# Splitting keys, queries and rotated products from their PSUM bank, and applying layer 1's norm after the transposes and projections

**Profiler page.** How to read it: one execution, slowest core, us unless ns; L and a number is a source line. 1 busy time by engine, 2 the same in 40 slices (tenths; PEclk the granted TensorE clock), 3 DMA queues, 4 the chain that set the end, 5 groups by cost and what they waited for, 6 DMA issues and landing times.

```text
span 464.9 us, 7186 instructions; the slowest of 8 cores (461.4 to 464.9 us)
## 1 busy us (share of the span) xinstructions
PE 393.8 (85%) x2650; PEld 366.1 (79%) x2650; DVE 314.7 (68%) x681; ACT 224.4 (48%) x415; POOL 181.5 (39%) x138
## 2 busy tenths in 40 slices
PE   0675999779998999996999999896879996878883
PEld 0675987769997999996889999896767786767772
DVE  4648935837775776665344775666875797889795
ACT  4614555146543346443325644344652756556743
POOL 0543546144002739304124400273390296554460
PEclk9979799999999999999999999999898999988898
DMA  7930040071103241004205202325970568521001
GB/s 226 322 105 1 1 151 31 29 229 62 47 3 124 91 152 49 19 3 179 92 0 182 87 6 82 74 79 165 234 252 1 189 230 307 181 91 67 27 0 45
DMA packets 15106, 48.95 MB, mean 105 GB/s; under 512 B 1744, under 2 KB 3792, under 8 KB 15072
## 3 DMA queue, kind: packets, MB, share of 16 engines
q1 hardware_dynamic: 14768, 48.31, 31.8%
q10 hardware_dynamic: 304, 0.19, 0.2%
HBM read 47.93 MB, written 0.56 MB: 104 GB/s over the span
## 4 chain that ended last, share of the span: by engine, by line
PE 54%; DVE 22%; DMA 8%; issue 7%; ACT 6%; SPq 1%; POOL 1%; DVEq 0%; ACTq 0%; POOLq 0%
PE J L686 37%; PE T L945 6%; PE S L993 4%; PE PV L1014 4%; DMA X<-in_x_own 4%; DVE KX L763 2%; DVE ssum L864 2%; DMA WVFRAW<-in_w_first 2%; DVE QD L783 1%; DMA BIAS_B<-cum_forget 1%; DVE rinv L1266 1%; PE PV L1026 1%; DVE W L630 1%; DVE hT L872 1%; DVE QD L777 1%
## 5 line engine op out<-in xcount | busy, mean ns | idle before, releaser
L630 POOL TENSOR_TENSOR W<-WRAW,W 128x1024 fp32r<-128x1024 f32 x45 | 112.4, 2515 | 126.6 <-ACT W L625 126.1
L686 PE MATMUL J<-W,hT 128*128 128x256 f32 x912 | 124.5, 291 | 1.5 <-DVE X L800 1.1
L686 PEld LDWEIGHTS J<-W,hT 128*128 128x128 f32 x912 | 116.0, 196 | 2.1 <-DVE X L800 1.3
L686 PE MATMUL J<-hT,W 128*128 128x512 f32 (+2 forms) x576 | 103.5, 340 | 0.0
L686 PEld LDWEIGHTS J<-hT,W 128*128 128x128 f32 x576 | 92.8, 196 | 7.6
L950 ACT ACTIVATE PT<-T 128x512 fp32r<-128x512 f32 (+1 forms) x72 | 33.7, 512 | 68.3 <-PE T L945 68.3
L625 ACT ACTIVATE W<-WRAW 128x1024 fp32r<-128x1024 f32 x48 | 49.1, 1051 | 0.4
L719 ACT ACTIVATE KX<-KT 64x512 fp32r<-64x512 f32 (+1 forms) x32 | 18.0, 563 | 54.8 <-DVE KT L759 54.6
L954 DVE TENSOR_TENSOR PT<-T,PT 128x512 fp32r<-128x512 f32 (+1 forms) x72 | 39.0, 579 | 6.8 <-ACT PT L950 6.5
L763 DVE TENSOR_TENSOR KX<-KT,KX 64x512 fp32r<-64x512 f32 (+1 forms) x32 | 28.5, 890 | 19.5 <-ACT KX L719 19.3
L686 PE MATMUL J<-WR,yT 128*128 128x512 f32 x144 | 39.3, 420 | 0.3 <-DVE yT L954 0.3
(11 more groups left out here) (143 smaller groups left out, 545.5 us busy)
## 6 DMA issues: line engine op xcount, KB each, us to landing
WRAW<-in_w_in SPq DMA_DIRECT2D x48, 512.0 KB, 5.2
WRRAW<-in_w_out SPq DMA_DIRECT2D x16, 512.0 KB, 4.9
xt<-in_xt SPq DMA_DIRECT2D x8, 512.0 KB, 15.7
BIAS_B<-cum_forget SPq DMA_DIRECT2D x8, 512.0 KB, 4.9
HK<-in_ext_bias SPq DMA_DIRECT2D x8, 192.0 KB, 4.2
WVFRAW<-in_w_first SPq DMA_DIRECT2D x2, 528.0 KB, 8.5
X<-in_x_own SPq DMA_DIRECT2D x1, 1024.0 KB, 16.4
HKS<-in_ext_bias SPq DMA_DIRECT2D x1, 768.0 KB, 11.3
```

The costliest lines, as they stand in the source:

```text
L630: eng.tensor_tensor(parts[LO], raw, parts[HI].bitcast(F32), ALU.subtract)\
L686: mm = nc.tensor.matmul(J[gr.g % 3][:, 0:width(gr)], lhsT, rhs, start=(m == 0), stop=(m == per - 1))
```

**Old kernel.**

| what | value |
| --- | --- |
| median of 3 runs (lowest to highest) | 471.08 us (469.51 to 476.86) |
| the profiled execution's own time | 466.66 us |
| its span, slowest of the 8 cores | 464.9 us (461.4 to 464.9) |
| PE busy | 393.8 us, 85% of the span |
| DVE busy | 314.7 us, 68% |
| ACT busy | 224.4 us, 48% |
| POOL busy | 181.5 us, 39% |
| chain that ended last, by engine | PE 54%, DVE 22%, DMA 8%, issue 7%, ACT 6% |

**Task.**

```python
def layer_ab(x, norm_g, w_in, rel_bias, f_bias, w_out):
    h = rms_norm(x, norm_g)
    qa, ka, va, qb, kb, vb, f_logit, gate = split_cols(h @ w_in, ...)
    ya = chunked_relbias_attention(heads(qa), heads(ka), heads(va), rel_bias)
    yb = forgetting_attention(heads(qb), heads(kb), heads(vb), log_f)
    y = concatenate([ya, yb]) * jax.nn.silu(gate)
    return x + y @ w_out

def layer_c(x, norm_g, w_in, sinks, w_out):
    h = rms_norm(x, norm_g)
    q, k, v, gate = split_cols(h @ w_in, ...)
    q, k = rope(q, pos), rope(k, pos)
    y = sliding_window_sink_gqa(q, k, v, sinks) * jax.nn.silu(gate)
    return x + y @ w_out

# x is (1024, 1024) float32; the output is rms_norm(layer_c(layer_ab(x))), with
# rms_norm(x, g) = x * rsqrt(mean(x * x) + 1e-6) * g
```

**Patch.** Keys and queries of layer 0 are multiplied by the root in their PSUM bank, in place, and both halves of the split read the bank; the repeated query halves are written by the split itself. The factor at a gate is applied by ScalarE. In layer 1 the transposes take the rows X1 before they are normed: the weights of the norm come in at the transposes' evacuation, the row's root at the projections' evacuation (rotation, V1, gates, and the factor `rinv` of the output). The rotation's second product stays in the bank, the repeated keys are written by the split, and the sum of `rs` and `es` is taken one column at a time. The broadcast load of `norm_1` is gone, its values ride in `small`, and the items "rms" and "norm1" change places in the schedule.

```diff
-    items += a[:1] + [("rms", 1), ("mic", w, 8)] + a[1:] + [("norm1", 1), ("mic", w, 9)]
+    items += a[:1] + [("norm1", 1), ("mic", w, 8), ("rms", 1)] + a[1:] + [("mic", w, 9)]
...
-    items += out_late(0) + [("square", 0), ("rms", 0)]
-    items += gates(0) + [("rot", 1)] + queries(1) + [("norm1", 0)] + gates(1) + [("rot", 2)]
+    items += out_late(0) + [("square", 0)]
+    items += gates(0) + [("norm1", 0), ("rot", 1)] + queries(1) + [("rms", 0)] + gates(1) + [("rot", 2)]
...
                 for h in range(2):
                     ins = nc.scalar.activation(KX[own(h), gr.i // 2 * 2 + h, token_range(gr)],
-                                               KT[own(h), 0:width(gr)], ACT.Copy)
+                                               j[own(h), 0:width(gr)], ACT.Copy)
...
                 for h in range(2):
-                    ins = nc.scalar.activation(QD[own(h), HI, 2 * gr.i + h, :], KT[own(h), 0:QT], ACT.Copy)
+                    for rows in (own(h), other(h)):
+                        ins = nc.scalar.activation(QD[rows, HI, 2 * gr.i + h, :], j[own(h), 0:QT], ACT.Copy)
...
-                ins = nc.scalar.activation(SG[:, gr.i, :], j[:, 0:CB], ACT.Tanh, scale=rsh[:, gr.i:gr.i + 1])
+                half = rsh[:, gr.i:gr.i + 1]
+                nc.scalar.activation(SG[:, gr.i, :], j[:, 0:CB], ACT.Tanh, scale=half).then_inc(s_tanh, 1)
+                act.wait_ge(s_tanh, OWN * gr.n + gr.i + 1)
+                ins = nc.scalar.activation(SG[:, gr.i, :], SG[:, gr.i, :], ACT.Identity, bias=half, scale=half)
...
-                dve.wait_ge(s_ql, OWN * (gr.n + 1))
-                wait(dve, s_kx, 4 * gr.n + gr.i)
-                nc.vector.tensor_tensor(KT[:, 0:width(gr)], j[:, 0:width(gr)], R[:, tok], ALU.mult).then_inc(s_j, 1)
+                nc.vector.tensor_tensor(j[:, 0:width(gr)], j[:, 0:width(gr)], R[:, tok], ALU.mult).then_inc(s_kq, 1)
                 dve.wait_ge(s_jhi, gr.e + 1)
                 for h in range(2):
                     head = gr.i // 2 * 2 + h
-                    ins = nc.vector.tensor_tensor(KX[other(h), head, tok], KT[own(h), 0:width(gr)],
+                    ins = nc.vector.tensor_tensor(KX[other(h), head, tok], j[own(h), 0:width(gr)],
                                                   KX[own(h), head, tok].bitcast(F32), ALU.subtract)
...
-                nc.vector.scalar_tensor_tensor(KT[:, 0:QT], j[:, 0:QT], -0.125, R[:, P * T0:SEQ],
-                                               ALU.mult, ALU.mult).then_inc(s_j, 1)
+                nc.vector.scalar_tensor_tensor(j[:, 0:QT], j[:, 0:QT], -0.125, R[:, P * T0:SEQ],
+                                               ALU.mult, ALU.mult).then_inc(s_kq, 1)
                 dve.wait_ge(s_jhi, gr.e + 1)
                 for h in range(2):
                     head = 2 * gr.i + h
-                    ins = nc.vector.tensor_tensor(QD[own(h), LO, head, :], KT[own(h), 0:QT],
-                                                  QD[own(h), HI, head, :].bitcast(F32), ALU.subtract)
-                ins.then_inc(s_ql, 1)
-                dve.wait_ge(s_ql, OWN * gr.n + gr.i + 1)
-                for h in range(2):
-                    head = 2 * gr.i + h
-                    ins = nc.vector.tensor_copy(QD[other(h), :, head, :], QD[own(h), :, head, :])
-                ins.then_inc(s_qd, 1)
-                return
+                    for rows in (own(h), other(h)):
+                        ins = nc.vector.tensor_tensor(QD[rows, LO, head, :], j[own(h), 0:QT],
+                                                      QD[own(h), HI, head, :].bitcast(F32), ALU.subtract)
             elif gr.what == "G":
-                nc.vector.scalar_tensor_tensor(SG[:, gr.i, :], SG[:, gr.i, :], 1.0, j[:, 0:CB],
-                                               ALU.add, ALU.mult).then_inc(s_j, 1)
-                dve.wait_ge(s_j, gr.g + 1)
-                nc.vector.tensor_scalar(SG[:, gr.i, :], SG[:, gr.i, :], rsh[:, half], None, ALU.mult)
-                return
+                ins = nc.vector.tensor_tensor(SG[:, gr.i, :], j[:, 0:CB], SG[:, gr.i, :], ALU.mult)
...
-            nc.vector.tensor_tensor(qr[:, 0:n], qr[:, 0:n], QS[:, 0:n], ALU.add).then_inc(s_rope, 1)
+            return nc.vector.tensor_tensor(qr[:, 0:n], turned, qr[:, 0:n], ALU.add)
...
+                if UNITS[unit].what == "KV":
+                    ins = nc.vector.tensor_tensor(repeated(unit, h)[LO], columns, hi.bitcast(F32), ALU.subtract)
             ins.then_inc(s_lo, 1)
-            gr = UNITS[unit]
-            if gr.what == "KV":
-                dve.wait_ge(s_lo, TUSE["rot", unit] + 1)
-                tok = slice(P * gr.i, P * gr.i + P)
-                for h in range(2):
-                    ins = nc.vector.tensor_copy(KX1[other(h), :, h, tok], KX1[own(h), :, h, tok])
-                ins.then_inc(s_kdup1, 1)
...
-            nc.vector.tensor_tensor(rinv[:, p % 4, :], rs[:, p % 4, :], es[:, p % 4, :], ALU.add).then_inc(s_tot, 1)
+            for h in range(2):
+                ins = nc.vector.tensor_scalar(rinv[:, p % 4, h:h + 1], rs[:, p % 4, h:h + 1], es[:, p % 4, h:h + 1],
+                                              root1[:, 0:1], ALU.add, ALU.mult)
+            ins.then_inc(s_tot, 1)
...
-                            act_hi(use, parts[HI], four(use))
+                            act.wait_ge(s_tr, use + 1)
+                            for k in range(4):
+                                ins = nc.scalar.activation(parts[HI][:, k, :], four(use)[:, k, :], ACT.Copy,
+                                                           scale=g1[:, 4 * c + k:4 * c + k + 1])
+                            ins.then_inc(s_hi, 1)
...
-                            dve_lo(use, parts[LO], four(use), parts[HI])
+                            dve.wait_ge(s_hi, use + 1)
+                            for k in range(4):
+                                ins = nc.vector.scalar_tensor_tensor(parts[LO][:, k, :], four(use)[:, k, :],
+                                                                     g1[:, 4 * c + k:4 * c + k + 1],
+                                                                     parts[HI][:, k, :].bitcast(F32),
+                                                                     ALU.mult, ALU.subtract)
+                            ins.then_inc(s_lo, 1)
...
                         rstd_chain(ALONE + OWN - 1 - i)
-                        dve.wait_ge(s_tail, 64)
-                        scaled(NT + OWN - 1 - i, HN1[:, i, :], X1[:, i, :], GB1[:])
+                        nc.vector.tensor_scalar(rsh1[:, i:i + 1], rstd[:, a], 0.5, None, ALU.mult).then_inc(s_rsh1, 1)
```

More of the change, by code:

```diff
@@ L397, in step_use, with build_trunk @@
     return TUSE["step", step // STEPS, step % STEPS, CHUNKS - 1]
-def build_trunk(nc, xt, x_own, w_first, w_in_0, w_in_1, w_out_0, w_out_1, small, ext_bias, norm_1, norm_f,
+def build_trunk(nc, xt, x_own, w_first, w_in_0, w_in_1, w_out_0, w_out_1, small, ext_bias, norm_f,
                 c_square, c_window, c_rope, c_pad, out):
@@ L484, in build_trunk @@
         XG0 = at("XG0", [P, NK, P], F32, r_pt + 4096)
-        r_kt = space(2048)
-        KT = at("KT", [P, 512], F32, r_kt)
+        r_kt = space(128)
         fl = at("fl", [8, SEQ], F32, r_pt + 4096)
@@ L495, in build_trunk @@
         nsink = SMALL[:, 32:32 + HEADS]
+        g1 = SMALL[:, 32 + HEADS:40 + HEADS]
         HK = put("HK", [P, 384])
@@ L504, in build_trunk @@
         rsh = put("rsh", [P, OWN])
+        rsh1 = put("rsh1", [P, OWN])
+        root1 = put("root1", [P, 1])
         farc = put("farc", [P, OWN + 1, 8])
@@ L514, in build_trunk @@
         ss, var, rstd = [put(name, [P, NT]) for name in ("ss", "var", "rstd")]
-        sd, r0, nt1, nt2 = [at(name, [P, NT], F32, r_kt + 1920 + 32 * i) for i, name in
+        sd, r0, nt1, nt2 = [at(name, [P, NT], F32, r_kt + 32 * i) for i, name in
                             enumerate(("sd", "r0", "nt1", "nt2"))]
@@ L539, in build_trunk @@
         s_rr = sem("root_rows_copied")
-        s_ql = sem("query_groups_lo_written")
         s_rsh = sem("half_roots_ready")
-        s_kx = sem("key_groups_written")
-        s_qd = sem("query_groups_written")
+        s_kq = sem("key_and_query_groups_times_root")
+        s_tanh = sem("gates_halfway")
         s_idr = sem("rounded_consts_ready")
@@ L583, in build_trunk @@
         s_qr = sem("rope_products")
-        s_rope = sem("rotated_ready")
-        s_kdup1 = sem("layer1_keys_repeated")
+        s_rsh1 = sem("layer1_half_roots_ready")
+        s_root1 = sem("layer1_own_root_ready")
         s_tot = sem("totals_ready")
@@ L689, in pe_group, with rooted @@
                 mm.then_inc(s_proj, 1)
+        def rooted(gr):
+            return sum(g.what in ("K", "Q") for g in GROUPS[:gr.g])
         def own(h):
@@ L704, in act_group @@
             if gr.what in "KQ":
-                act.wait_ge(s_j, gr.g + 1)
+                act.wait_ge(s_kq, rooted(gr) + 1)
             else:
@@ L814, in dve_group @@
                 dve_rope(gr, 2)
```

(71 more changed lines are left out.)

24 lines of the change are left out of this document (7 added, 17 removed).

**Estimate beforehand.** TensorE's projections bound the kernel's middle, VectorE where the change acts. Gains of 7, 4, 2 and 4 us less a charge of 3 gave 14 us off 471: 457 us, range 449 to 466.

**Outcome.** Run time went down by 1.2%.

The changed kernel takes 465.27 us, the median of 13 runs, against 471.08 us over 13 runs of the kernel before. The ratio is 0.988, with a 95% interval from 0.985 to 0.992: 1.2% faster, 5.8 us, less than half of the forecast 14, and at the slow end of the forecast's range of 449 to 466. The medians are over all executions, and every ratio compares only those in which no die ran slow.

A forecast was written before the change was run, and what follows sets the result against it.

The forecast's parts named there:

- operations with all inputs in SBUF wait behind GpSimd: Where the change acts, VectorE work lies behind GpSimd: 512-column key split 882 ns, against 548 for 128x384 from PSUM.
- The gross sum of 17 us: All gains before the charge: 7 us from 378 us on, 4 and 2 from 140 us, 4 from two other windows.
- the end of the kernel: From 378 us, 87 us: sums 6.6%, rotation's last step 3.0%, repeated keys 2.8% of the chain, 10.8 us; 7 come back.
- the windows of layer 0: Key, query and gate work in the 110 us from 140 us and two other windows: 10 us back.
- 4 for keys and queries: In the 110 us from 140 us, key split 6.4% and query steps 5.2% of the chain, 12.8 us; a third back.
- 2 for a gate: In the 110 us from 140 us, a gate's 2.44 us scaling behind GpSimd leaves VectorE: 2 us back.
- the other windows: Two windows besides the 110 us from 140 us: 4 us back between them.
- the charge of 3 us: Added work: ScalarE writes each query group four times, not twice; layer 1's norm takes four small operations for one.
- The way to slower: PSUM bank held until its split ends; TensorE loses 1 us at each of 24 query and key groups: 481 us.

**Why the forecast's direction was right and its size wrong.**

The main cause of the measured outcome: taking operands from PSUM, dropping the copies and taking the sums by column won 14.5 us, and the norm's part of the same change (its new place, and a new refinement of its root) cost about 9 of them. The whole change but the norm took 455.86 us against 470.39, a ratio of 0.972 (0.967 to 0.978), and the whole change 465.27 against 471.08, a ratio of 0.988 (0.985 to 0.992): 14.5 us against 5.8.

- **That operations with all inputs in SBUF wait behind GpSimd, and that PSUM operands and one-column sums end it, was right.** With nothing but the rotation's last step, the repeated keys and the sums changed, the kernel took 460.43 us against 470.35. Over the 8 cores of the kernel before, 32 of the 64 sums of two columns began while GpSimd had an instruction under way and took 825 to 2376 ns, and the other 32 took 147 to 161. In the run with one-column sums 74 of 128 began beside GpSimd, and all 128 took 201 to 211 ns. How the 14.5 us divide between ended waits and dropped copies was not separated.
- **The gross sum of 17 us came out nearly right by luck, its shares did not.** The forecast put 7 us on the end of the kernel and 10 on the windows of layer 0 (4 for keys and queries, 2 for a gate, 4 for the other windows). Alone, layer 1's part gave 9.9 us and layer 0's part 6.0. The windows were over-priced because the chain of waits there lists VectorE steps that TensorE did not stand for: in the kernel before TensorE ran one block of matmuls from 148.4 to 165.4 us while the chain named the key splits. From 106 to 250 us it was busy 137.75 of 144 us before and 139.78 with layer 0's part alone, so 6.3 us was all that could come back there and 2.0 did. The forecast also set the 882 ns of a 512-column key split beside the 548 ns of a 384-column one from PSUM; at equal width PSUM took 685. The two rows, before and with layer 0's part alone (busy us and instructions of TensorE, its weight loads, VectorE, ScalarE and GpSimd, then granted clock, DMA share and GB/s):

```profile
106.00:250.00 144.00, 137.75 (x994) 131.81 (x993) 89.55 (x204) 61.61 (x118) 46.20 (x46) 0.99 0.22 72
...
106.00:250.00 144.00, 139.78 (x1009) 133.83 (x1008) 75.60 (x198) 66.89 (x130) 45.58 (x48) 0.99 0.23 79
```

- **The end of the kernel was under-priced.** Only the named steps of the chain were counted, though 13.1% of it stood there as "issue", and the three longest of these gaps (2.87, 1.82 and 1.75 us) are the time of a copy of the repeated keys or of the rotation's last step. The longest, in the chain and in VectorE's timeline of the kernel before:

```profile
406.25 2.87 issue
...
406.28 2.75 DVE L1201 CAST KX<-KX 64x256 fp32r<-64x256 f32 x2
```

- **The step that failed is the charge of 3 us for what the change adds.** It named two things, the query group that ScalarE writes four times and the four small operations of the norm that stand for one. The query splits cost nothing that shows: with layer 0's part alone VectorE takes up the first key group at 70.2 us, as before at 70.3. The norm's part cost about 9 us, and not by the length of its operations but by what it set off in two other places, at the start and ahead of layer 1's scores.
- **At the start it is a collision, which the forecast did not look at.** The change also refines the inverse root one column at a time. The chain that ran on two columns took VectorE 1.4 us and takes 1.7, enough to let GpSimd's weight split start 0.1 us ahead of VectorE's low part of the seventh row tile rather than 0.1 us behind it. The low part then takes 3.3 us rather than 1.2, TensorE stands 2.6 us, its next 24 matmuls run at a mean granted clock of 0.66 and take 4.6 us rather than 3.2, and VectorE takes up the first key group 4 us later. With the columns refined together again the low part took 1.21 us, the first key group was taken up at 70.1 us rather than 74.3, and the kernel took 458.94 us; with GpSimd's split merely moved back, 461.71 us.
- **Ahead of layer 1's scores it is the norm's place.** The forecast counted no gain for it and no loss but its small operations. At the first transposes it did win 4.2 us (24.8 to 20.6 from the first residual addition). But the second tile's transposes were moved ahead of work that TensorE had done in the meantime: it waits 3.57 us for two transpose banks, then runs at the lower level of its clock (granted 0.50), and ScalarE loads two tables more. From the first residual addition to layer 1's first scores the changed kernel takes 66.8 us, with the old order of the second norm 63.0, and without the norm's part 62.4. So the early transposes were worth nothing in the end; that the first scores wait for the second tile, the gates and two query groups all the same is the likely reason, and is argued.
- **The way to slower did not happen.** A bank held until its split ends was feared to cost TensorE 1 us at each of 24 groups. With layer 0's part alone the windows became 5.7 us shorter, and no wait of TensorE for a projection's bank stands in the changed kernel's list of waits.

What stays open: the first key, the first residual addition, layer 1's first scores and the last addition bound stretches that differ by 4.5, 3.1, 4.4 and 0.9 us between the changed kernel and the one without the norm's part, medians over the cores, and so by more than the 9 us of the slowest cores. The 3.1 us are those of the windows (265.6 against 262.5), whose code is the same. That stretch ends at the landing of the residual rows on 7 of 8 cores in the changed kernel and on 4 of 8 without the norm's part, which may be the reason and was not tested. Nor were the old order of the second norm and the old refinement put back together.

**What to carry to other kernels.**

Before an operation with all its inputs in SBUF is shortened, see whether it waits: a mean well above that of the same width from PSUM (882 against 688 ns), or a two-column sum that takes 1.2 us on average, was time behind GpSimd here, and one operand in PSUM or a one-column form with a pointer operand (a second operand of one value per row) got it back. Before a wait is priced by its share of the chain, see how long TensorE really stands in that stretch. Change such waits in one step and the order of the work in another, since a gain of 14 us and a loss of 9 looked here like a change that does little. After any edit, look through the starts of VectorE's and GpSimd's SBUF work that lie within 0.2 us of each other: which of the two is first can decide more than the edit itself.

**What the runs showed of the hardware.**

- Who waits is decided by 0.1 us. On all 40 cores of the five kernels in which VectorE's low part started 0.04 to 0.14 us ahead of GpSimd's split, it took 1.20 to 1.23 us and the split 3.3 to 3.4; on all 16 cores of the two in which it started 0.09 to 0.13 us behind, it took 3.29 to 3.34 us and the split 2.3. A loss of 2.1 us on VectorE became 3.1 to 4.5 us at the first key group, by way of TensorE's wait and its clock.
- The one-column sums did not wait. With one pointer operand the 128 of a run took 201 to 211 ns each, with two 260 to 275, beside two-column sums that took 147 to 161 ns alone and 825 to 2376 beside GpSimd.
- A table load of ScalarE costs its own 1.28 us and no more here: the gates' function starts at 388.78 us, 0.01 us after a load that began at 387.49. The Trainium skill (ScalarE: Activation LUTs, What ACT_TABLE_LOAD costs) gives 2.66 us in total with a drain; in this trace the measurement decides, and it shows no drain of that length.
- The cores of one execution lie apart by more than this change is worth: 8.6 to 20.6 us in 13 undisturbed executions of the kernel before, 9.4 to 16.5 in 10 of the changed one. The time is that of the last core, and the profiled execution of the kernel before, with 3.5 us, is an exception.
